# Earlier row scaling for the next input, and first convolution taps on ScalarE, in an eight-core encoder kernel

## The edit

ScalarE squares the x rows of block b+2 at gate/up steps 4 to 7 (8 to 11 before) and scales them at 9 to 12 (14 to 17 before). SyncE issues their transposes behind the gate/up pieces 17, 19 (two) and 21 (15, 17, 19 and 21 before), and the next block's first two gate/up pieces ahead of the first transpose of h. From block 2 on, ScalarE writes the first tap of each long convolution chunk (`tap0`) and of each short one (`first_tap`), so that a block has 120 long taps left on VectorE instead of 124. VectorE does 14 of them between its GLU, y and h rows, 8 between the taps of the short convolution, and none in a row behind it (before: 16 between, 5 behind). The additions for the LayerNorm come ahead of the first down gains.

```diff
...
+        def tap0(b, c):
+
+            e.wait_ge(dve_glu, 4 * b.i + c + 1)
+            if c == 0:
+                e.wait_ge(dve_ln, LN_N * b.i)
+                e.wait_ge(act_lnsq, 4 * b.i)
+            if b.kind == "s":
+                e.wait_ge(dve_hist, c + 1)
+            elif b.first:
+                e.wait_ge(pl_hist, hist_ms(b) - 8 + 2 * c + 1)
+            else:
+                e.wait_ge(pl_ta, pool_tail(blocks[b.i - 1]) - 4 + c + 1)
+            e.activation(out=nview(ac_t[:, c, 0:b.N], b), in_=aview(a_ext, c, b, 0, b.L, KA - 1), func=AF.Identity,
+                         scale=pT[:, c, 0:1], bias=pT[:, c, 31:32]).then_inc(act_tap0, 1)
+
+        def first_tap(b, c):
+
+            n = p2_no(b, c)
+            e.wait_ge(dve_p2, p2_at(n, 1))
+            if c == 0:
+                e.wait_ge(act_fsq, f_no(blocks[b.i - 2], 1, 3))
+            if c == 1:
+                e.wait_ge(dve_ln, LN_N * b.i)
+            e.wait_ge(dve_p2, p2_at(n - 2, 5))
+            e.activation(out=nview(p2_u[c % 2][:, 0:b.N], b), in_=aview(cv_ext, c, b, 0, b.L, KB - 1), func=AF.Copy,
+                         scale=pT[:, c, 34:35]).then_inc(act_u0, 1)
...
-                    if 8 <= j < 8 + n2.TT:
-                        x_square(n2, j - 8)
-                    if 14 <= j < 14 + n2.TT:
-                        x_scale(n2, j - 14)
+                    if 4 <= j < 4 + n2.TT:
+                        x_square(n2, j - 4)
+                    if 9 <= j < 9 + n2.TT:
+                        x_scale(n2, j - 9)
...
+            if nx is not None and not early:
+                for c in range(4):
+                    ln_square(nx, c)
             for tt in range(b.TT):
                 down_square(b, 0, tt)
             if nx is not None and not early:
-                for c in range(4):
-                    ln_square(nx, c)
                 ln_stats(nx)
                 for c in range(4):
                     ln_out(nx, c)
...
-            for c in range(4):
+            p1_chunk(n2, 0)
+            for c in range(1, 4):
                 p1_chunk(n2, c)
+                tap0(n2, c - 1)
+            tap0(n2, 3)
             m_square(nx, 0)
             m_square(nx, 1)
             h_square(nx, 0)
@@ -887,8 +935,10 @@
             h_square(nx, 2)
             p2_chunk(n2, 0)
             h_square(nx, 3)
+            first_tap(n2, 0)
             for c in range(1, 4):
                 p2_chunk(n2, c)
+                first_tap(n2, c)
...
-                    e.wait_ge(dve_conv, conv_no(b, c, k - 1))
+                    if k == 1 and b.i >= 2:
+                        e.wait_ge(act_tap0, tap0_no(b, c))
+                    else:
+                        e.wait_ge(dve_conv, conv_no(b, c, k - 1))
                     e.scalar_tensor_tensor(out=acv, in0=src, scalar=pT[:, c, k:k + 1], in1=acv, op0=ALU.mult,
                                            op1=ALU.add).then_inc(dve_conv, 1)
...
-            between()
-            if c == 0 and b.i > 1:
-                e.wait_ge(act_fsq, f_no(blocks[b.i - 2], 1, 3))
-            if c == 1 and b.i > 1:
-                e.wait_ge(dve_ln, LN_N * b.i)
-            if n >= 2:
-                e.wait_ge(dve_p2, 5 * (n - 2) + 5)
-            e.wait_ge(dve_p2, 5 * n + 1)
-            e.tensor_scalar(out=uv, in0=aview(cv_ext, c, b, 0, b.L, KB - 1), scalar1=pT[:, c, 34:35], scalar2=None,
-                            op0=ALU.mult).then_inc(dve_p2, 1)
+            between_early()
+            if b.i < 2:
+                if n >= 2:
+                    e.wait_ge(dve_p2, p2_at(n - 2, 5))
+                e.wait_ge(dve_p2, p2_at(n, 1))
+                e.tensor_scalar(out=uv, in0=aview(cv_ext, c, b, 0, b.L, KB - 1), scalar1=pT[:, c, 34:35], scalar2=None,
+                                op0=ALU.mult).then_inc(dve_p2, 1)
             for k in range(1, KB):
                 between()
-                e.wait_ge(dve_p2, 5 * n + 1 + k)
+                if k == 1 and b.i >= 2:
+                    e.wait_ge(act_u0, 4 * (b.i - 2) + c + 1)
+                else:
+                    e.wait_ge(dve_p2, p2_at(n, 1 + k))
                 e.scalar_tensor_tensor(out=uv, in0=aview(cv_ext, c, b, k, b.L, KB - 1), scalar=pT[:, c, 34 + k:35 + k],
                                        in1=uv, op0=ALU.mult, op1=ALU.add).then_inc(dve_p2, 1)
-            between()
+            between_early()
...
                 conv(nx)
+                ln_adds(nx)
             f_gain0(b)
             if nx is not None and not early:
-                ln_adds(nx)
                 ln_var(nx)
                 ln_z_steps(nx)
...
+            history(n2, 0)
             for c in range(4):
                 p1_chunk(n2, c)
                 y_row(b, c)
-            history(n2)
+                conv(n2, (0, 2, 2, 3)[c])
+            history(n2, 1)
             h_gain(nx, 0)
             h_row(nx, 0)
             h_gain(nx, 1)
+            conv(n2, 3)
             h_row(nx, 1)
             h_norm(nx, 0)
             h_gain(nx, 2)
+            conv(n2, 2)
             h_row(nx, 2)
             h_norm(nx, 1)
             h_gain(nx, 3)
+            conv(n2, 2)
             h_row(nx, 3)
             h_norm(nx, 2)
             p2_chunk(n2, 0, n2)
@@ -1256,7 +1314,6 @@
             h_norm(nx, 3)
             for c in range(1, 4):
                 p2_chunk(n2, c, n2)
-            conv(n2, 5)
...
-                if n2 is not None and kind == "gu" and k in (15, 17, 19, 21) and (k - 15) // 2 < n2.TT:
-                    turn_x(n2, (k - 15) // 2)
+                if n2 is not None and kind == "gu" and k in (17, 19, 21):
+                    for tt in {17: (0,), 19: (1, 2), 21: (3,)}[k]:
+                        if tt < n2.TT:
+                            turn_x(n2, tt)
...
-            turn_h(nx, 0)
             load_piece(n)
             load_piece(n + 1)
+            turn_h(nx, 0)
...
```

More of the change, by code:

```diff
@@ L266, in build_program @@
     act_msq, act_hsq, act_hT, act_r0 = sem("act_msq"), sem("act_hsq"), sem("act_hT"), sem("act_r0")
+    act_tap0, act_u0 = sem("act_tap0"), sem("act_u0")
     act_fsq, act_ta, act_tb, act_aux, act_cast = sem("act_fsq"), sem("act_ta"), sem("act_tb"), sem("act_aux"), sem("act_cast")
@@ L290, in build_program, with convs_before, tap0_no, p2_at @@
     TAP_NO = {w: n + 1 for n, w in enumerate(TAPS)}
+    TAPS_V = [w for w in TAPS if w[1] > 0]
+    TAP_NO_V = {w: n + 1 for n, w in enumerate(TAPS_V)}
+    def convs_before(b):
+        return 124 * min(b.i, 2) + 120 * max(b.i - 2, 0)
+    def tap0_no(b, c):
+        return 4 * (b.i - 2) + c + 1
+    def p2_at(n, step):
+        return 5 * n + step if n < 8 else 40 + 4 * (n - 8) + (step if step == 1 else step - 1)
     def conv_no(b, c, k):
-        return 124 * b.i + TAP_NO[c, k]
+        return convs_before(b) + (TAP_NO[c, k] if b.i < 2 else TAP_NO_V[c, k])
     LN_ADD, LN_VAR, LN_N = 6, 7, 15
@@ L408, in p2_chunk, with history @@
             in_group(g, b, i, k0 + 2, c % 2, pe_p2)
-            B.give(v + 1, dve_p2, 5 * n + 1)
+            B.give(v + 1, dve_p2, p2_at(n, 1))
             B.give(v, act_vs, n + 1)
-            B.give(g, dve_p2, 5 * n + 5)
-        def history(b):
+            B.give(g, dve_p2, p2_at(n, 5))
+        def history(b, which):
             if b.kind != "s":
                 return
[L417 to L420, removed]
-                for c in range(4):
[L422 to L425, removed]
+            if which == 0:
+                e.wait_ge(ld_cache, 32)
+            rows = b.nseg * (KB - 1 if which else KA - 1)
+            k = take(("hist", which))
+            for c in range(4):
+                ins = e.transpose(out=bank(k)[:, c * 128:c * 128 + rows], in_=cache_t[which][0:rows, c * 128:(c + 1) * 128],
+                                  identity=ident_f[0:rows, 0:rows])
+            ins.then_inc(pe_hist, 1)
+            B.give(k, dve_hist, 4 * which + 4)
         def tail(b, which, si):
@@ L433, in tail @@
                 else:
-                    e.wait_ge(dve_p2, 5 * (p2_no(b, 3) + 1))
+                    e.wait_ge(dve_p2, p2_at(p2_no(b, 3), 5))
             k = take((which, b.i, si))
@@ L629, in p2_chunk @@
             if n >= 2:
-                e.wait_ge(dve_p2, 5 * (n - 2) + 1)
+                e.wait_ge(dve_p2, p2_at(n - 2, 1))
             e.activation(out=sg_in(c)[:, 0:b.N], in_=bank(bk["vv", b.i, c], b.N), func=AF.Copy).then_inc(act_vs, 1)
+        def tap0(b, c):
[21 more added lines that the diff above has]
+                         scale=pT[:, c, 34:35]).then_inc(act_u0, 1)
         def ln_square(b, c):
@@ L708, in gate @@
                 nxt = blocks[b.i + 1] if b.i < LASTB else b
-                e.wait_ge(dve_p2, 5 * (p2_no(nxt, 3) + 1))
+                e.wait_ge(dve_p2, p2_at(p2_no(nxt, 3), 5))
             e.activation(out=sg_gu(j)[:, 0:b.N], in_=bank(bk["gu", b.i, j], b.N), func=AF.Silu).then_inc(act_silu, 1)
@@ L909, in conv @@
             at = conv_at.get(b.i, 0)
-            for c, k in TAPS[at:at + n]:
```

(32 more changed lines are left out.)

## What the kernel has to compute

```python
def mixer(h, hist_a, hist_b, w_in, conv_a_w, conv_a_b, ln_g, ln_b, conv_b_w, w_out):
    p = jnp.einsum("btd,de->bte", h, w_in)              # 1024 -> 2560
    a_val, a_gate, g_b, g_c, v = jnp.split(p, [D_A, 2 * D_A, 2 * D_A + D_B, 2 * D_A + 2 * D_B], axis=-1)
    a = a_val * jax.nn.sigmoid(a_gate)
    a, new_a = causal_dwconv(a, hist_a, conv_a_w)       # width 31: the long convolution
    a = jax.nn.silu(layer_norm(a + conv_a_b, ln_g, ln_b))
    u, new_b = causal_dwconv(g_c * v, hist_b, conv_b_w) # width 3: the short convolution
    bo = g_b * u
    return jnp.einsum("bte,ed->btd", jnp.concatenate([a, bo], axis=-1), w_out), new_a, new_b

m, na, nb = mixer(rms_norm(x, norm_mix_pre), ...)
x = x + rms_norm(m, norm_mix_post)
f = swiglu(rms_norm(x, norm_ffn_pre), w_gate_up, w_down)  # 1024 -> 2 * 2816 -> 1024
x = x + rms_norm(f, norm_ffn_post)
```

## Baseline

| | before |
|---|---|
| time, median of 3 runs | 3134.08 us (3052.03 to 3344.29) |
| the profiled execution's own time | 3052.75 us |
| its span (slowest core; others from 3031.4) | 3051.2 us |
| PE busy | 2784.1 us (91%) |
| DVE busy | 2412.0 us (79%) |
| ACT busy | 858.3 us (28%) |
| gate/up matmuls (L484), idle before them | 103.6 us, of which 82.6 us until a ring piece of ws_gu had landed |
| input projection matmuls (L375), idle before them | 46.6 us, of which 40.4 us until VectorE's cv_ext (L977) |
| one tap of the long convolution on VectorE (L932), mean for 512 columns | 746 ns |
| its first tap (L928) | 545 ns |
| first tap of the short convolution (L987) | 494 ns |

### One profiled run, no edit

The page is one execution under the profiler, slowest core; times in us unless marked ns, Lnnn a source line. Parts: engine busy times, 40 slices in busy tenths (PEclk is TensorE's granted clock), DMA queues, the critical chain, the costliest instruction groups (busy, mean ns, idle before and its releaser), DMA issues.

```text
span 3051.2 us, 44393 instructions; the slowest of 8 cores (3031.4 to 3051.2 us)
## 1 busy us (share of the span) xinstructions
PE 2784.1 (91%) x12641; PEld 1277.1 (42%) x12889; DVE 2412.0 (79%) x3662; ACT 858.3 (28%) x1540; POOL 255.1 (8%) x505
## 2 busy tenths in 40 slices
PE   6367999999998999999999999999999999989898
PEld 3123444444444444444444444444444444434445
DVE  6876797887969688796969879696978979696842
ACT  5142322223232222323222222323222232322221
POOL 2200100101010010101001010100001010100000
PEclk9778999999999999999999999999999999999999
DMA  9999456654554554554454554454455545445437
GB/s 258 164 129 188 167 153 186 181 157 153 177 156 150 178 183 159 157 175 143 161 193 152 169 183 156 149 172 160 152 186 187 158 146 188 144 143 193 151 121 256
DMA packets 293480, 513.87 MB, mean 168 GB/s; under 512 B 141580, under 2 KB 180116, under 8 KB 293241
## 3 DMA queue, kind: packets, MB, share of 16 engines
q1 hardware_dynamic: 254252, 458.97, 47.9%
q0 software_dynamic: 29760, 19.40, 5.8%
q10 hardware_dynamic: 9229, 32.64, 3.2%
HBM read 458.64 MB, written 57.54 MB: 169 GB/s over the span
## 4 chain that ended last, share of the span: by engine, by line
PE 72%; issue 8%; DMA 6%; DVE 6%; ACT 4%; SPq 1%; POOL 1%; DVEq 0%; ACTq 0%; POOLq 0%
PE ps L484 38%; PE ps L507 17%; PE ps L375 11%; PE ps L464 5%; DMA ring<-ws_gu 3%; DVE xn L1079 2%; DMA actT<-w_in 1%; DMA hnT<-xn 1%; DVE tmps L992 1%; ACT tmps L723 1%; DVE cv_ext L977 1%; ACT xn L693 1%; DVE ac L932 1%; ACT tmps L640 1%; SPq L1419 1%
## 5 line engine op out<-in xcount | busy, mean ns | idle before, releaser
L932 DVE SCALAR_TENSOR_TENSOR ac<-a_ext,pT,ac 128x512 f32<-128x512 f32 (+1 forms) x2040 | 1380.3, 730 | 9.8
L484 PE MATMUL ps<-hnT,ring 128*128 128x512 bf16 (+1 forms) x5871 | 1290.9, 380 | 103.6 <-DMA ring<-ws_gu 82.6
L484 PEld LDWEIGHTS ps<-hnT,ring 128*128 128x128 bf16 x5984 | 592.4, 99 | 795.4 <-issue 153.2
L507 PE MATMUL ps<-ring,actT 128*128 128x512 bf16 x2845 | 628.7, 379 | 3.1
L375 PE MATMUL ps<-xnT,ring 128*128 128x512 bf16 (+1 forms) x2510 | 559.7, 381 | 46.6 <-DVE cv_ext L977 40.4
L710 ACT ACTIVATE tmps<-ps 128x512 f32<-128x512 f32 (+1 forms) x374 | 216.7, 584 | 1067.2 <-PE ps L484 783.3
L507 PEld LDWEIGHTS ps<-ring,actT 128*128 128x128 bf16 x2904 | 284.2, 98 | 347.3 <-issue 8.6
L375 PEld LDWEIGHTS ps<-xnT,ring 128*128 128x128 bf16 x2560 | 254.4, 100 | 347.2 <-issue 74.4
L1089 DVE TENSOR_TENSOR actT<-ps,tmps 128x512 bf16<-128x512 f32 (+1 forms) x374 | 250.9, 671 | 105.1 <-PE ps L484 88.8
L723 ACT ACTIVATE tmps<-ps 128x512 f32<-128x512 f32 x132 | 77.0, 598 | 361.7 <-PE ps L507 361.7
L1070 DVE SCALAR_TENSOR_TENSOR x<-tmps,st,x 128x1024 f32<-128x1024 f32 x66 | 84.6, 1284 | 80.0 <-POOL st L1266 78.3
(11 more groups left out here) (93 smaller groups left out, 1381.5 us busy)
## 6 DMA issues: line engine op xcount, KB each, us to landing
ring<-ws_gu SPq DMA_DIRECT2D x374, 512.0 KB, 5.2
ring<-ws_dn SPq DMA_DIRECT2D x170, 512.0 KB, 4.7
ring<-ws_in SPq DMA_DIRECT2D x150, 512.0 KB, 3.9
y_p<-x SPq DMA_DIRECT2D x64, 512.0 KB, 4.5
x<-x_p ACTq DMA_DIRECT2D x56, 512.0 KB, 7.6
ws_gu<-w_gu POOLq DMA_DIRECT2D x22, 512.0 KB, 76.9
ring<-ws_dn SPq DMA_DIRECT2D x34, 256.0 KB, 3.4
actT<-w_in SPq DMA_DIRECT2D x6, 1024.0 KB, 17.6
```

Source lines behind the costliest of these rows:

```text
L484: ins = e.matmul(out=bank(k + half, b.N), lhsT=wv[:, dc, (j % 2) * 128:(j % 2) * 128 + 128], rhs=hnT[:, dc, 0:b.N], start=(dc == 0), stop= ...
L507: ins = e.matmul(out=bank(banks[tt]), lhsT=actT[:, fc, tt * 128:(tt + 1) * 128], rhs=sl[:, f, :], start=(fc == 0), stop=(fc == NFC - 1))
L932: e.scalar_tensor_tensor(out=acv, in0=src, scalar=pT[:, c, k:k + 1], in1=acv, op0=ALU.mult, op1=ALU.add).then_inc(dve_conv, 1)
```

## On the chip

Run time went down by 3.4%.

The changed kernel is faster: the ratio of its time to that of the kernel before is 0.9656, with a 95% interval of 0.9624 to 0.9689. In the profiled executions 3052.75 us became 2947.22 us. The forecast was 2947 us, 2905 to 3010. The medians of 4 runs each, 3096.53 us before and 3029.55 us after, hold executions in which the cores of one die had a lower granted clock and took longer, so the ratios and the times given from here on leave such executions out, and where there is no other only the cores of the other die are compared.

What follows compares the result with a forecast made beforehand. TensorE was taken to bound the kernel, its standing still being what could be regained: 3053 - 88 - 25 = 2940 us, less a little gain lost to new VectorE waits, gave 2947 us, between 2905 and 3010.

Steps and rivals of the forecast that it cites:

- The first term: In gate/up, weight loads no longer held up by the x transposes: some 6 us in each of 15 blocks, 85 to 90 us.
- nothing at the start: About 20 of the 82.6 us of waits for this cause lie at the start, where nothing changes.
- The second term: In the second projections, TensorE's stall shrinks from 2.39 to 1 us: 1.4 to 3 us a block, 20 to 45 us.
- The taps put between the h rows fit its idle gaps.: Between the h rows, the moved taps fit VectorE's idle gaps of 1.4 to 2.1 us.
- The chunk itself: In the second projections, VectorE's product for chunk 1 comes about 1.4 us earlier, with three taps fewer since chunk 0's.
- The wait for ScalarE's tap: Between the products of chunks 0 and 1, VectorE waits some 0.4 us for ScalarE's tap.
- new waits of a full VectorE in gate/up: In gate/up, where VectorE is nearly full, a little of the gain comes back as new waits: 2940 becomes 2947 us.
- The rival: ScalarE's late taps stall TensorE at each chunk, some 10 us a block, 3110 us; slower by over 2% had chance 0.04.

Runs made afterwards that it cites:

- the x part: The kernel before, with only ScalarE's earlier squares and scales of x and the later x transposes in SyncE's program: 2961.12 us, ratio 0.9689.

## Review

### Why the total was right, and which term was not

**Main cause.** The kernel became faster because TensorE no longer waits for gate/up weights. Before, SyncE's program stood for 23 us in each of 15 gate/up stretches at the first transpose of x, whose row ScalarE had not yet scaled (and for 6 to 9 us more at the third), and issued none of the weight loads behind it; the ring of eight weight pieces ran dry. Idle time of the gate/up matmuls for ring pieces was 82.6 us and is 9.4 us. With the earlier scaling and the later transposes alone the kernel took 2961.12 us, ratio 0.9689 of the whole 0.9656; with only these undone it took 3041.74 us, ratio 0.9961. The wait needed both faults at once. With only ScalarE's scaling moved, the queue's pause was 6.2 us, and the kernel took 2956.87 us; with only the transposes moved back by two pieces the pause was still 16.5 us, and cores 4 to 7 took 2944.0 to 2959.0 us (the others, at a lower clock, 2980.3 to 2991.1).

**The first term, 85 to 90 us from the ring, was right in cause and size, but not in where it lies.** With this part alone the profiled span fell from 3051.2 to 2961.5 us, 89.7 us. Idle time of gate/up gave 69.9 of that (103.6 to 33.7 us), and TensorE's busy time 12.2 (2784.1 to 2771.9): the 63 matmuls behind such a stall took 15.25 us where 32 without one take 7.07. The rest is idle time in other places. The forecast had some 6 us in each of 15 blocks and nothing at the start. Between the stalls in the second projections, 13 full blocks took 2277.2 us before (398.31 to 2675.54) and 2194.3 with this part alone (393.28 to 2587.62), 6.4 us a block. The 15 stretches with the pause count the one at the start, though. The wait there, which was to stay, shrank from 20.4 to 9.2 us, and the way from the start of this gate/up to the next stall in the second projections from 187.0 to 180.6 us. What lies behind the 13 blocks gave 1.8 us. So the blocks brought a little less than counted, and the start made up for it.

**The second term was wrong in its mechanism and size.** The forecast took TensorE's stall in the second projections to shrink from 2.39 us to 1, worth 20 to 45 us, by first taps on ScalarE and by taps of the long convolution (one multiply-add over a chunk each) in VectorE's idle gaps. The stall grew to 2.77 us, as VectorE's product for chunk 1, which ends it, came 0.38 us later against TensorE, not 1.4 us earlier. Two steps failed:

- "The taps put between the h rows fit its idle gaps." They fit VectorE's gaps by their length: the row update after three taps began 0.60 us after them. But GpSimd computes the factor of that row in the same gap, and its power step took 0.79 to 0.86 us beside the taps instead of 0.57; the small step ahead of it took 0.48 us instead of 0.22 in two of the three gaps. By the start of the short convolution the chain was 1.24 us late: from the first row update to chunk 0's product VectorE took 19.25 us (1548.14 to 1567.39), and 18.01 us before (1602.32 to 1620.33). With these seven taps moved behind the second projections the power step took 0.57 us again, the stall was about 1.54 us, and the kernel took 2924.22 us. So the part of the change that was to use the gaps cost 25 us.
- The chunk itself was forecast 1.4 us shorter and became 0.86 us shorter: 5.69 us from product to product (1567.39 to 1573.08), 6.55 before. One of the two taps taken out was the cheap first one of a later chunk (0.45 us from start to start), and VectorE starts the last product 0.19 us later, as no tap now lies ahead of it. The wait for ScalarE's tap was as forecast, 0.37 us.

Before, the first row update, then the two steps of GpSimd in a gap without taps:

```profile
1602.32 1.28 DVE L1070 SCALAR_TENSOR_TENSOR x<-tmps,st,x 128x1024 f32<-128x1024 f32 x1
...
1611.49 0.22 POOL L1264 TENSOR_SCALAR st<-st 128x1 f32<-128x1 f32 x1
1611.86 0.57 POOL L1266 TENSOR_TENSOR st<-st,neghalf 128x1 f32<-128x1 f32 x1
```

After, the same with taps, and the products of chunks 0 and 1:

```profile
1548.14 1.29 DVE L1122 SCALAR_TENSOR_TENSOR x<-tmps,st,x 128x1024 f32<-128x1024 f32 x1
...
1557.80 0.48 POOL L1321 TENSOR_SCALAR st<-st 128x1 f32<-128x1 f32 x1
1558.42 0.86 POOL L1323 TENSOR_TENSOR st<-st,neghalf 128x1 f32<-128x1 f32 x1
...
1567.39 0.68 DVE L1029 TENSOR_TENSOR cv_ext<-ps,tmps 128x512 f32<-128x512 f32 x1
...
1573.08 0.68 DVE L1029 TENSOR_TENSOR cv_ext<-ps,tmps 128x512 f32<-128x512 f32 x1
```

**Why the sum came out nevertheless.** The taps as a whole gave 10 to 12 us by the ratios (0.9689 to 0.9656 on top of the x part, 0.9961 without it). The intervals of the first two overlap, but the profiles agree: the 13 blocks took 2183.3 us with the taps as changed and 2194.3 without, and the span was 15.8 us shorter. The forecast had 20 to 45 us, 25 in its sum, less 7 for new waits of a full VectorE in gate/up, which is 18. Those waits did not come either: idle time ahead of gate/up for other causes than ring pieces fell from 21.0 to 12.6 us. In the profiles against the x part alone, the taps lowered idle time ahead of gate/up from 33.7 to 22.0 us and ahead of the LayerNorm matmuls from 55.6 to 50.7 us (0.33 us a block had been lost there), and raised it ahead of the input projections from 43.6 to 50.2 us. So what they gave came from places that the forecast did not name. That the profiled execution took 2947.22 us, the forecast figure itself, is luck: the mis-sized term was small beside the first, and errors of both signs cancelled.

**The rival, late taps of ScalarE that stall TensorE at each chunk with 3110 us, did not come.** VectorE waits for ScalarE's short tap 60 times, 20.8 us in all, 0.35 us each, and TensorE still stalls at one chunk only of the four.

GpSimd's slower step agrees with the Trainium skill ("SBUF — State Buffer", SBUF: two separate sides): VectorE and GpSimd share a pair of SBUF ports, held for a whole instruction by whichever starts first, for VectorE's instructions with two SBUF inputs against GpSimd's that read SBUF. A tap reads two SBUF tensors. The runs show the delay and its end; they do not show the port: the step grew by 0.22 to 0.29 us, where a tap takes 0.67 us from start to start.

### What to carry to other kernels

Find the instruction at which an in-order queue of loads waits for computed data, and measure its pause against what the ring still holds: 23 us ran this ring dry, 16.5 us with two more pieces asked for did not. Either producing the data earlier or issuing more loads ahead of the wait was enough here, and both together brought no more. Before filling idle gaps of VectorE on a chain that goes through GpSimd, count GpSimd's steps in that gap as slower (here 0.57 us became 0.79 to 0.86 us), and look for work off that chain to put there.

### What was not expected of the hardware

GpSimd's step of 0.57 us takes 0.79 to 0.86 us beside taps of VectorE with both tensors in SBUF; over the run its mean went from 592 to 732 ns, and to 612 ns with the seven taps moved. Beside VectorE's product of a PSUM and an SBUF tensor it kept its 0.57 us in the kernel before (start 1610.83, the product from 1610.01 to 1611.23, so 0.40 us of it side by side). In the short convolution of the kernel before it took 0.74 us (start 1621.16) beside two first taps, which read one SBUF tensor each, and the start of a third tap.

TensorE's granted clock after stalls of nearly one length is not always the same. After 2.4 to 3.2 us of idle time 24 matmuls took between 5.34 us (clock 1.00, that is 2.4 GHz) and 8.22 us, and stalls of 3.12 and 3.15 us were followed by either. A stretch of the changed kernel behind the stall of 3.15 us (length, busy us and instructions of each engine, granted clock, DMA share, GB/s):

```profile
1908.27:1912.00 3.73, 3.73 (x9) 1.32 (x10) 3.26 (x6) 1.21 (x2) 0.00 (x0) 0.50 0.90 265
```

Its clock of 0.50 is the lower level, 1.2 GHz. After the stalls of 1.5 to 1.9 us of the kernel without taps between the h rows they took 5.34 us in each of the 13 full blocks from 500 us on. So a shorter stall also gave back clock: the busy time of these matmuls fell from 559.8 to 548.7 us.
